# When the sync queue issues the DRAM-to-DRAM cache copies of a two-layer decoder step

## The diff under test

The helper `copies` goes, with its two calls behind the window loads of layer B (15 copies). In MLP 0 a copy follows every third block instead of every second (the blocks 42, 45, ... 69: 10 copies instead of 16). Behind block 86 (`B_UP1 - 1`) stand 20 copies in a row. Behind the blocks from 87 on still one each until the list is empty, now to block 112: 26 copies. The order of the list is the same.

```diff
-            def copies(n):
-
-                for d, s in shifts[:n]:
-                    sp.dma_start(d, s).then_inc(S["copies_done"], 16)
-                del shifts[:n]
-
...
                     if i < 4:
                         window_loads(sp, i, p_landed)
-                        copies(7 if i == 2 else 8)
                     else:
...
                 if i < B_AOUT:
                     n_copies = 1 if i >= 4 and i % 4 else 0
                 elif B_UP0 <= i < B_BIN:
-                    n_copies = 1 if i % 2 == 0 else 0
+                    n_copies = 1 if i % 3 == 0 else 0
                 else:
-                    n_copies = {B_UP0 - 1: 16}.get(i, 1 if i >= B_UP1 else 0)
-                copies(n_copies)
-            copies(len(shifts))
+                    n_copies = {B_UP0 - 1: 16, B_UP1 - 1: 20}.get(i, 1 if i >= B_UP1 else 0)
+                for d, s in shifts[:n_copies]:
+                    sp.dma_start(d, s).then_inc(S["copies_done"], 16)
+                del shifts[:n_copies]
+            while shifts:
+                d, s = shifts.pop(0)
+                sp.dma_start(d, s).then_inc(S["copies_done"], 16)
```

## The computation

```python
for i in range(DEPTH):                     # DEPTH = 2
    yp, ys = mixer(rms_norm(h, norm_mix[i]))          # A for i = 0, B for i = 1
    hp, hs = hp + yp, hs + ys
    hp = hp + squared_relu_mlp(rms_norm(hp, norm_mlp[i]), mlp_w_up[i], mlp_w_down[i])
    hs = hs + squared_relu_mlp(rms_norm(hs, norm_mlp[i]), mlp_w_up[i], mlp_w_down[i])
...
    keep = min(window, past_len + nt)
    new_bufs.append(kv_all[:, kv_all.shape[1] - keep:])   # a cache window, moved on by one row
```

## Where the time went without the edit

| | us |
|---|---|
| median of 3 runs | 1704.34 |
| lowest and highest run | 1682.95, 1709.72 |
| the profiled execution | 1682.95 |
| its span, first to last instruction | 1681.3 |
| mean granted TensorE clock in it | 0.964 of full speed |

### Its profile

How to read it: one execution, slowest core, us unless ns; L and a number is a source line. 1 busy time by engine, 2 the same in 40 slices (tenths; PEclk the granted TensorE clock), 3 DMA queues, 4 the chain that set the end, 5 groups by cost and what they waited for, 6 DMA issues and landing times.

```text
span 1681.3 us, 23452 instructions
## 1 busy us (share of the span) xinstructions
PE 1573.0 (94%) x8593; PEld 1276.9 (76%) x8593; DVE 662.9 (39%) x1526; ACT 389.6 (23%) x1179; POOL 203.4 (12%) x301
## 2 busy tenths in 40 slices
PE   6999999999989999999999999999997779999996
PEld 5877777766778888887888887886764447888885
DVE  2246501117872321003577675326546552321001
ACT  1011111114331000002466663115532221000001
POOL 1100000012230200001111120004533320000000
PEclk8799999999999999999899999999989898999998
DMA  5499998999959997887799991419956878998740
GB/s 183 159 352 383 397 395 336 339 378 351 329 194 232 295 359 283 293 292 139 120 141 148 150 185 43 130 60 353 345 182 227 278 279 280 365 364 298 268 139 26
DMA packets 170946, 423.33 MB, mean 252 GB/s; under 512 B 10376, under 2 KB 131536, under 8 KB 168032
## 3 DMA queue, kind: packets, MB, share of 16 engines
q1 hardware_dynamic: 147840, 344.27, 62.5%
q0 software_dynamic: 19312, 67.47, 15.1%
q10 hardware_dynamic: 3696, 10.32, 1.7%
HBM read 413.88 MB, written 192.48 MB: 361 GB/s over the span
## 4 chain that ended last, share of the span: by engine, by line
PE 83%; DVE 7%; DMA 6%; issue 2%; ACT 1%; SPq 0%; POOL 0%; ACTq 0%; DVEq 0%; POOLq 0%
PE bank L624 21%; PE bank L790 14%; PE bank L777 12%; PE bank L706 4%; PE bank L857 3%; PE bank L860 3%; PE bank L809 3%; PE bank L862 3%; DMA a_win_sample<-oT 2%; PE bank L717 2%; PE bank L661 2%; PE bank L754 1%; DMA wring<-mlp_w_up 1%; PE bank L1020 1%; PE bank L880 1%
## 5 line engine op out<-in xcount | busy, mean ns | idle before, releaser
L624 PE MATMUL bank<-hT,wring 128*128 128x264 f32 (+1 forms) x1488 | 356.5, 395 | 0.5 <-DVE area L1336 0.5
L624 PEld LDWEIGHTS bank<-hT,wring 128*128 128x128 f32 (+1 forms) x1488 | 281.0, 194 | 68.1 <-issue 8.2
L790 PE MATMUL bank<-area,wring 128*128 128x264 f32 x1024 | 228.4, 386 | 2.8 <-DVE area L1288 2.8
L777 PE MATMUL bank<-hT,wring 128*128 128x264 f32 x1024 | 228.4, 386 | 1.5 <-DMA wring<-mlp_w_up 1.5
L790 PEld LDWEIGHTS bank<-area,wring 128*128 128x128 f32 x1024 | 194.4, 190 | 36.7 <-DVE area L1286 3.6
L777 PEld LDWEIGHTS bank<-hT,wring 128*128 128x128 f32 x1024 | 194.5, 190 | 35.2 <-DVE area L1286 2.0
L1652 ACT ACTIVATE turned<-xT 128x264 f32<-128x264 f32 x40 | 16.9, 423 | 539.0 <-DVE xT L1292 454.0
L1292 DVE TENSOR_TENSOR xT<-bank,xT 128x264 f32<-128x264 f32 x16 | 6.9, 432 | 220.3 <-PE bank L790 220.3
L1286 DVE SCALAR_TENSOR_TENSOR area<-bank,rv 128x264 f32 x64 | 27.7, 432 | 161.8 <-PE bank L777 161.1
L565 POOL TENSOR_SCALAR area<-ident,small 128x128 f32<-128x128 f32 x96 | 56.3, 602 | 178.1 <-DVE small L1369 178.1
L1218 DVE TENSOR_TENSOR area<-bank,rv 128x264 f32<-128x264 f32 x48 | 20.8, 432 | 112.0 <-PE bank L624 112.0
(11 more groups left out here) (311 smaller groups left out, 2326.0 us busy)
## 6 DMA issues: line engine op xcount, KB each, us to landing
a_win_sample<-cache_a_win SPq DMA_DIRECT2D x64, 2047.0 KB, 19.5
wring<-a_w_in SPq DMA_DIRECT2D x36, 1024.0 KB, 12.6
wring<-mlp_w_up SPq DMA_DIRECT2D x32, 1024.0 KB, 11.3
wring<-mlp_w_down SPq DMA_DIRECT2D x32, 1024.0 KB, 5.2
a_win_sample<-cache_a_win SPq DMA_DIRECT2D x16, 2044.0 KB, 19.1
cring<-cache_a_win POOLq DMA_DIRECT2D x24, 1024.0 KB, 12.0
cring<-cache_b_kv POOLq DMA_DIRECT2D x62, 256.0 KB, 6.5
cring<-cache_b_kv SPq DMA_DIRECT2D x50, 256.0 KB, 7.9
```

Of the source, the lines that this page charges most:

```text
L624: mm = pe.matmul(bk[half if bank is None else bank][0:width, 0:R], wring[:, blk % NW, c, half * P:half * P + width], rhs[:, c, :], start=( ...
L777: mm = pe.matmul(bk[half][:, 0:R], wring[:, blk % NW, c, half * P:(half + 1) * P], hT[:, c, :], start=(c == 0), stop=(c == DC - 1))
L790: mm = pe.matmul(bk[half][:, 0:R], wring[:, blk % NW, c, half * P:(half + 1) * P], upT[:, f * R:(f + 1) * R], start=(f == 0), stop=(f == F ...
```

## Timing with the edit

Slower: a run takes 6.1% more time than it did.

The changed kernel takes 1797.4 us (median of four runs, 1793.1 to 1798.6), the kernel before 1707.0 in its four (1683.0 to 1750.0): a difference of 90 us. In some executions of most kernels of this study, the one before included, the mean granted clock is lower and the time up to 5% longer, so every ratio here is formed without executions more than 1.5% above the fastest of their kernel. The ratio is 1.061, interval 1.049 to 1.073, thus some 103 us: the changed kernel is slower. Between the two profiled executions it is 104.8 us (spans 1786.1 and 1681.3).

A forecast was written before the change was run, and what follows sets the result against it. TensorE was taken to set the time as long as its weights arrive, with DMA also at its limit in MLP 1's first half. 102.1 + 10.2 + 2.4 - 1.5 = +113.2 us on 1704.3 gave 1817.5 us, range 1775 to 1850.

The forecast's parts named there:

- The order in the queue, and the wait: Before MLP 1, block 87 lands in order behind the twenty copies, so TensorE waits 102.1 us.
- Blocks 88 to 97: In MLP 1, ten blocks each arrive behind a block-and-copy pair, 8.16 us against TensorE's 7.14: 10.2 us.
- The clock after the wait: At the start of MLP 1, TensorE restarts slowly after idling, costing 2.4 us.
- Rival B: TensorE's clock stays low through blocks 88 to 97: +36 us, thus 1853; chance 0.05.
- The removed copies: Six fewer in MLP 0 save 1.5 us; fifteen fewer ahead of layer B's prompt attention save 0.
- The base: Median of the kernel before, 1704.3 us, 21.4 above its profiled execution, to which +113.2 us was added.
- A: In MLP 1 weights get round the copies, so bytes bind: +69.5 us, 1752 profiled or 1774 median; chance 0.06.
- C: Weights pass all copies, which run at 397 GB/s: not slower, 1684 us profiled or 1705 median; chance 0.04.

The follow-up runs named there:

- e4_pool20: The changed kernel with its twenty copies issued by GpSimd on its own queue instead of SyncE's; ratio 1.066 against the kernel before.
- e9_pool_small: The changed kernel with its twenty copies on GpSimd's queue, each cut in two halves of its rows; ratio 1.078 against the kernel before.
- e6_no_burst: The changed kernel with the twenty copies spread one each behind blocks that had none, the last fourteen after block 118; ratio 1.030 against the kernel before.
- e2_drop15: The kernel before with the fifteen copies ahead of layer B's prompt attention left out; median 1740.5 us, inconclusive by its time.
- e5_binproj: The kernel before with six copies from MLP 0 and one from MLP 1 moved behind blocks 76 to 82 of layer B's input projection; ratio 1.002.

## Review

### Why the prediction came out as it did

- *The order in the queue, and the wait.* The forecast was 102.1 us before block 87; 99.0 were measured. Its terms: the burst 130.6 us, measured 1517.0 - 1389.1 = 127.9 (block 86 landed at most 11.3 us after its issue at 1377.8); block 87 behind it 3.1, measured 2.8. The rate taken from the sixteen copies of the earlier trace rows came close: 6.53 forecast, (1517.0 - 1395.4) / 19 = 6.40 measured. The reason "in order in SyncE's queue" holds for this change (block 87 landed 2.8 us behind the last of the twenty), but it was too narrow: from GpSimd's queue the last stretch was 110.4 us longer, against 112.9. The 16 engines are the resource, and `e4_pool20` and `e9_pool_small` show them taking turns between two queues, packet for packet.
- *Blocks 88 to 97.* 10.2 forecast; nine waits sum to 9.1 us, and restarting after each adds about 0.24 us (7.38 against 7.14 for 32 matmuls), some 2 us in all. Right in kind and size.
- *The clock after the wait.* 2.4 forecast; the first 64 matmuls took 16.60 us where two blocks at full clock take 14.3 and a restart 0.24: 2.1 us. Rival B, the clock staying low, did not happen: the blocks with gaps ran at 7.38 us each and a granted clock of 1.00.
- *The sum of this stage.* From the end of the output projection to the last instruction the kernel before took 1681.3 - 1428.8 = 252.5 us, the changed one 1786.1 - 1420.9 = 365.2: +112.7, against 102.1 + 10.2 + 2.4 = 114.7 forecast.
- *The removed copies.* MLP 0 was forecast at -1.5 us. The changed kernel has no wait there, but the runs show that such a wait comes and goes between 0 and 3.1 us, so that it was gone is luck. The fifteen copies were forecast at 0, and the prompt attention shows it (107.1 and 107.2 us).
- *The gap that is left.* The changed kernel's profiled execution reached the output projection's end 7.9 us earlier, and so its span is 104.8 us longer and not 112.7. Of these, 6.4 us had arisen by the first scores of layer A's prompt attention (368.9 us against 375.3), where no instruction of the change lies. That is a difference between executions.
- *The base: the step that failed.* On the profiled execution the forecast was 1796.2 us, and that execution took 1787.8. For the median I added 21.4 us, because the median of the three runs of before stood above the profiled one, with the words that nothing in the sum depends on the difference. That was wrong: the median is 1797.4, against 1817.5 forecast. The changed kernel's runs did not have the spread that I had added. Later runs of the kernel before point to the clock as its source: those of 1674 to 1687 us list mean granted clocks of 0.962 to 0.969, one of 1700.8 us lists 0.953 and one of 1756.4 us 0.919, and in six of the twelve traces layer B's prompt attention took 11 to 77 us longer at a clock below 1.00. But none of the longer runs of the kernel before was traced, so for that kernel the stage is inferred and not shown. The executions should have been compared before one of them, or their median, was taken as a base.
- *The rivals.* A (weights pass copies, +69.5) and C (not slower) did not happen. `e4_pool20` and `e9_pool_small` let the weights pass by another way, and the time stayed. That also takes away what made A cheap: it counted the burst's work as spread over the slack of the whole of MLP 1, and only `e6_no_burst`, which really spreads it, gets that.

The Trainium skill's rule in "DMA: Bandwidth & Descriptors", section "Queues, rings and completion order", is that each engine goes round the queues that have work, one packet each. By that rule a second queue gives a fair share of turns and not of bytes, and the trace agrees, in packets as the profile counts them: 748 against 747 with 32.61 MB against 0.75. I had read that section only for order within a queue, and expected short waits from a second one.

### What to carry to other kernels

Transfers that nothing waits for are still work for the engines on which weights depend: place them where DMA is idle, and estimate the price of a burst as its size times the time of one, less the slack of what is behind it (here 6.4 us a copy less 32 us). Moving them to GpSimd's queue did not help; the engines took turns by packet, and a queue of 64 KB packets starved one of 1 KB packets. Before a median is used as a base, look whether its spread sits in one stage.

### What the runs showed of the hardware beyond that

- SyncE can be held at one issue for as long as a burst lasts: 117.97 us at the copy behind block 87 in the changed kernel, 114.02 us over the forty halves. No loss came from it in the changed kernel: the next block was issued at 1514.1 us, and TensorE took blocks 87 and 88 in one piece of 64 matmuls. How much may be outstanding was not settled: sixteen copies behind block 39 went out in 10.6 us in layer A, while in `e4_pool20` SyncE was held for 109.70 us at block 87 with only weight blocks outstanding on its own queue.
- Copies in 8 KB pieces ran at 298 GB/s, those in 64 KB pieces at 321 to 330.
- The granted clock of layer B's prompt attention was 0.50 in some executions and 1.00 in others, with the same instructions of TensorE. DMA beside it does not decide this alone. With DMA idle it was 0.50 in `e2_drop15` and 1.00 in the changed kernel; with DMA busy it was 1.00 in the kernel before and 0.50 in `e5_binproj`, with TensorE busy for all 60 us:

```profile
1150.00:1210.00 60.00, 60.00 (x217) 42.56 (x217) 20.30 (x90) 18.29 (x85) 17.62 (x30) 0.50 1.00 337
```

  What decides it is open.
